# Modulation weights of the start: from four column groups of TensorE to a split between TensorE and VectorE

### Which function is being tuned?

```python
# mod(v) = silu(v) @ w_ada + b_ada, cut into 6 vectors of 2048; the first two are sh (shift) and sc (scale)
sh, sc   = mod(c)[0:2048],     mod(c)[2048:4096]
csh, csc = mod(c_ctx)[0:2048], mod(c_ctx)[2048:4096]
h_lat = rmsnorm(x,   norm_mix_w) * (1 + sc)  + sh
h_ctx = rmsnorm(ctx, norm_mix_w) * (1 + csc) + csh
p_lat, p_ctx = h_lat @ w_in, h_ctx @ w_in        # and all that follows
```

### What does the change do?

`c2` now has two columns instead of 32, and `on_pe` divides the tiles: in even blocks TensorE takes tiles 0, 3, 5 and 7, in odd blocks 1, 4 and 7. All its products go to output rows 0 and 1 of the bank. VectorE takes the other tiles, 4 or 5 of a block: for each of the two pieces and each condition it multiplies 128x512 weights with a condition value per partition and adds to an accumulator `accm`. Two products with `sel` then sum the accumulators over the partitions into the same two rows (`ada_sum`), ScalarE copies two rows instead of 128, and `ada_tr` transposes them.

```diff
+def on_pe(c, k):
+    return k in ((1, 4, 7), (0, 3, 5, 7))[c % 2 == 0]
...
-    c2 = carve3(KT, 32)
+    accm = [[carve(512) for _ in range(2)] for _ in range(2)]
...
         def ada(c, k):                                   # sync: the loads
...
-            S.free("ada", c, k, by=("ada_pe", c, k))
+            S.free("ada", c, k, by=("ada_pe", c, k) if on_pe(c, k) else ("ada_v", c, k, 1))
...
         def ada(c, k):                                   # TensorE
+            if not on_pe(c, k):
+                return
...
             for i in range(2):
-                q = (2 * k + i) % 4
-                ins = mm(bank.t[32 * q:32 * q + 32, :], c2[:, 2 * k + i, :], b[:, i * 512:(i + 1) * 512], k < 2, k > 5)
+                ins = mm(bank.t[0:2, :], c2[:, 2 * k + i, :], b[:, i * 512:(i + 1) * 512], first and i == 0, False)
             ins.then_inc(*up("ada_pe", c, k))
+
+        def ada_sum(c):
+            ps, k = banks[3 + c % 2].t, max(i for i in range(8) if not on_pe(c, i))
+            g.wait_ge(*at("init_v", "sel"))
+            for v in range(2):
+                g.wait_ge(*at("ada_v", c, k, v))
+                ins = mm(ps[0:2, :], sel[:, v, :], accm[c % 2][v], False, v == 1)
+            ins.then_inc(*up("ada_sum", c))
 
         def ada_tr(c):
...
-            for i in range(4):
-                ins = mm(ps[:, 2 * i:2 * i + 2], rows[c % 2][:, i * P:(i + 1) * P], sel)
-            ins.then_inc(*up("ada_pe", "tr", c))
+            turn(lambda i: ps[:, 2 * i:2 * i + 2], lambda i: rows[c % 2][0:2, i * P:(i + 1) * P], 4, ident[0:2, 0:2]).then_inc(*up("ada_pe", "tr", c))
...
         def ada_sum(c):                                  # ScalarE
-            g.wait_ge(*at("ada_pe", c, 7), *(at("ada_pe", "tr", c - 2) if c > 1 else ()))
-            fn(rows[c % 2], banks[3 + c % 2].t, ACT.Copy).then_inc(*up("start_a", "row", c))
+            g.wait_ge(*at("ada_sum", c), *(at("ada_pe", "tr", c - 2) if c > 1 else ()))
+            fn(rows[c % 2][0:2, :], banks[3 + c % 2].t[0:2, :], ACT.Copy).then_inc(*up("start_a", "row", c))
...
+        def ada(c, k):                                   # VectorE
+            if on_pe(c, k):
+                return
+            b, ks = S.buf("ada", c, k), [i for i in range(k + 1) if not on_pe(c, i)]
+            g.wait_ge(*at(S.sem("ada", c, k), "ada", c, k))
+            for i in range(2):
+                for v in range(2):
+                    o, cv = accm[c % 2][v], csil[:, v, 2 * k + i:2 * k + i + 1]
+                    w = b[:, i * 512:(i + 1) * 512]
+                    if len(ks) == 1 and i == 0:
+                        g.wait_ge(*(at("ada_sum", c - 2) if c > 1 else ()))
+                        ins = ts(o, w, cv, None, ALU.mult)
+                    else:
+                        g.wait_ge(*(at("ada_v", c, k, v, 0) if i else at("ada_v", c, ks[-2], v)))
+                        ins = stt(o, w, cv, o, ALU.mult, ALU.add)
+                    ins.then_inc(*(up("ada_v", c, k, v) if i else up("ada_v", c, k, v, 0)))
```

More of the change, by code:

```diff
@@ L613 @@
 SEMS = ("small_in cst_in x_in ctx_in raw0 raw1 raw2 raw3 st0 st1 st2 st3 st4 st5 st6 st7 w0 w1 poolm_in dft1_in dft2_in xres_in "
-        "rc_in rs_in cond0 cond1 am_in stored zero hi lo used pool_mm ada_pe rms_pe tr_pe dt_pe ssd_pe pf_pe hg_pe at_pe "
-        "sum_p sum_v init_v mod_v start_v conv_v dt_v ssd_v pf_v merge_v res_v norm_v ffn_v hg_v at_v mat_v "
+        "rc_in rs_in cond0 cond1 am_in stored zero hi lo used pool_mm ada_pe ada_sum rms_pe tr_pe dt_pe ssd_pe pf_pe hg_pe at_pe "
+        "sum_p sum_v init_v ada_v mod_v start_v conv_v dt_v ssd_v pf_v merge_v res_v norm_v ffn_v hg_v at_v mat_v "
         "cond_a silu_a start_a sq_a conv_a tok_a dt_a ssd_a z_a pf_a gate_a norm_a ffn_a val_a hg_a at_a").split()
@@ L654, in program @@
     csil = near[:, 0:32].rearrange("p (v k) -> p v k", v=2)
+    c2 = near[:, 32:64].rearrange("p (k v) -> p k v", v=2)
     e_eps, h_eps = near[:, 64:65], near[:, 70:71]
     av64 = near[0:64, 65:66]
-    sel = near[:, 66:68]
+    sel = near[:, 66:70].rearrange("p (v w) -> p v w", v=2)
     avec = misc[:, 0:32].rearrange("p (v k) -> p v k", v=2)
@@ L955, in ada @@
         def ada(c, k):
+            if not on_pe(c, k):
+                return
             bank, b = banks[3 + c % 2], S.buf("ada", c, k)
[L957 to L961, removed]
+            S.claim(bank, "adaps", c)
+            S.free("adaps", c, by=("mod_v", "mv_first", c))
+            first = k == min(i for i in range(8) if on_pe(c, i))
+            g.wait_ge(*S.freed("adaps", c), *at("init_v", "c2"), *at(S.sem("ada", c, k), "ada", c, k))
             for i in range(2):
-                q = (2 * k + i) % 4
-                ins = mm(bank.t[32 * q:32 * q + 32, :], c2[:, 2 * k + i, :], b[:, i * 512:(i + 1) * 512], k < 2, k > 5)
+                ins = mm(bank.t[0:2, :], c2[:, 2 * k + i, :], b[:, i * 512:(i + 1) * 512], first and i == 0, False)
             ins.then_inc(*up("ada_pe", c, k))
+        def ada_sum(c):
[5 more added lines that the diff above has]
+            ins.then_inc(*up("ada_sum", c))
         def ada_tr(c):
             ps = banks[3 + c % 2].t
-            g.wait_ge(*at("start_a", "row", c), *at("init_v", "sel"))
-            for i in range(4):
-                ins = mm(ps[:, 2 * i:2 * i + 2], rows[c % 2][:, i * P:(i + 1) * P], sel)
-            ins.then_inc(*up("ada_pe", "tr", c))
+            g.wait_ge(*at("start_a", "row", c), *at("cst_in"))
+            turn(lambda i: ps[:, 2 * i:2 * i + 2], lambda i: rows[c % 2][0:2, i * P:(i + 1) * P], 4, ident[0:2, 0:2]).then_inc(*up("ada_pe", "tr", c))
         def rms_in(v):
@@ L1359, in attend @@
             ins.then_inc(*up("at_pe", "ao", h))
-        run(beats, {"ada": ada, "ada_tr": ada_tr, "rms_in": rms_in, "mm": product, "pool": pooled, "btok": btok, "xtok": xtok, "dt": dt, "ssd": ssd,
+        run(beats, {"ada": ada, "ada_sum": ada_sum, "ada_tr": ada_tr, "rms_in": rms_in, "mm": product, "pool": pooled, "btok": btok, "xtok": xtok, "dt": dt, "ssd": ssd,
                     "pool_fourier": pool_fourier, "ev_res": ev_res, "ctx2": ctx2, "norm2": norm2, "hgrn": hgrn,
@@ L1794, in dve @@
         e.memset(e_eps, EPS).then_inc(*up("init_v", "eps"))
-        e.memset(c2, 0.0).then_inc(*up("init_v", "c2z"))
-        g.wait_ge(*at("silu_a", 1), *at("init_v", "c2z"))
+        e.memset(sel, 0.0).then_inc(*up("init_v", "sel0"))
+        g.wait_ge(*at("init_v", "sel0"))
+        e.memset(sel[:, 0, 0:1], 1.0).then_inc(*up("init_v", "sel1"))
+        e.memset(sel[:, 1, 1:2], 1.0).then_inc(*up("init_v", "sel"))
+        g.wait_ge(*at("silu_a", 1))
         e.tensor_copy(c2[:, :, 0], csil[:, 0, :]).then_inc(*up("init_v", "c20"))
         e.tensor_copy(c2[:, :, 1], csil[:, 1, :]).then_inc(*up("init_v", "c2"))
-        g.wait_ge(*at("cst_in"))
-        e.tensor_reduce(sel, ident.rearrange("p (q c) -> p c q", q=4)[:, 0:2, :], AX.X, ALU.add).then_inc(*up("init_v", "sel"))
+        def ada(c, k):
[14 more added lines that the diff above has]
+                    ins.then_inc(*(up("ada_v", c, k, v) if i else up("ada_v", c, k, v, 0)))
         def norm_in(v):
@@ L2382, in attend @@
             tt(hT[1][:, 8 + h, CTX], sc[:, 0, 0:T], hT[0][:, 8 + h, CTX].bitcast(F32), ALU.subtract).then_inc(*up("at_v", "cat", 8 + h))
-        run(beats, {"norm_in": norm_in, "ada_tr": ada_tr, "ada_h": ada_h, "begin": begin,
+        run(beats, {"ada": ada, "norm_in": norm_in, "ada_tr": ada_tr, "ada_h": ada_h, "begin": begin,
                     "stage": stage, "mod": mod, "ev_dt": ev_dt, "dt": dt, "ev_conv": ev_conv, "ssd": ssd,
```

### What did one profiled run look like?

The page is one execution under the profiler, slowest core; times in us unless marked ns, Lnnn a source line. Parts: engine busy times, 40 slices in busy tenths (PEclk is TensorE's granted clock), DMA queues, the critical chain, the costliest instruction groups (busy, mean ns, idle before and its releaser), DMA issues. The chain is left out here.

```text
span 3391.4 us, 58545 instructions
## 1 busy us (share of the span) xinstructions
PE 3270.3 (96%) x24840; PEld 3058.6 (90%) x24840; DVE 2294.0 (68%) x3280; ACT 1560.1 (46%) x2193; POOL 196.9 (6%) x364
## 2 busy tenths in 40 slices
PE   7989999899999989999999999999999899999999
PEld 4678788699999989999999989998888899999999
DVE  3476666457777877689887666776777677555554
ACT  3445445444444354444444555555455544444443
POOL 0000000000111000000001000101000000000000
PEclk8999999999999999999999999999999999999999
DMA  8632223468889768888787555555544587665565
GB/s 328 250 118 87 69 100 137 161 213 291 294 304 308 261 223 283 284 276 282 270 270 265 189 190 195 206 192 186 192 153 162 196 278 276 194 197 194 194 191 184
DMA packets 202437, 732.94 MB, mean 216 GB/s; under 512 B 23232, under 2 KB 23488, under 8 KB 201664
## 3 DMA queue, kind: packets, MB, share of 16 engines
q1 hardware_dynamic: 151632, 540.70, 46.3%
q0 software_dynamic: 49824, 183.52, 16.2%
q10 hardware_dynamic: 720, 4.98, 0.4%
HBM read 727.01 MB, written 2.10 MB: 215 GB/s over the span
## 5 line engine op out<-in xcount | busy, mean ns | idle before, releaser
L940 PE MATMUL ps<-hT,whi 128*128 128x256 f32 (+1 forms) x11360 | 2151.7, 292 | 0.0
L940 PEld LDWEIGHTS ps<-hT,whi 128*128 128x128 f32 x11360 | 1779.6, 189 | 57.4 <-issue 7.0
L940 PE MATMUL ps<-hT,wlo 128*128 128x256 f32 (+1 forms) x5680 | 1694.6, 298 | 45.2 <-DVE hT L1787 15.0
L1839 DVE TENSOR_TENSOR wlo<-raw,whi 128x1024 fp32r<-128x1024 f32 (+1 forms) x978 | 1175.4, 1207 | 722.6 <-ACT whi L1424 719.5
L1424 ACT ACTIVATE whi<-raw 128x1024 fp32r<-128x1024 f32 (+1 forms) x978 | 1014.5, 1042 | 830.0 <-PE ps L940 821.2
L940 PEld LDWEIGHTS ps<-hT,wlo 128*128 128x128 f32 x5680 | 1079.2, 190 | 107.1 <-issue 67.1
L940 PE MATMUL ps<-t,whi 128*128 128x256 f32 x3136 | 539.7, 278 | 0.0
L940 PEld LDWEIGHTS ps<-t,whi 128*128 128x128 f32 x3136 | 475.2, 189 | 0.2
L940 PE MATMUL ps<-t,wlo 128*128 128x256 f32 x1568 | 437.1, 279 | 7.4 <-DVE wlo L1839 7.4
L940 PEld LDWEIGHTS ps<-t,wlo 128*128 128x128 f32 x1568 | 296.1, 189 | 8.7 <-DVE wlo L1839 8.4
L940 PE MATMUL ps<-t 128*128 128x256 f32 (+5 forms) x1248 | 240.9, 410 | 27.1 <-DMA t<-in_w_ada_s 13.0
(11 more groups left out here) (231 smaller groups left out, 1579.6 us busy)
## 6 DMA issues: line engine op xcount, KB each, us to landing
raw<-in_w_in_s SPq DMA_DIRECT2D x250, 512.0 KB, 4.7
t<-in_w_mod POOLq DMA_DIRECT2D x192, 512.0 KB, 4.8
raw<-in_w_ffn_gu SPq DMA_DIRECT2D x176, 512.0 KB, 5.3
raw<-in_w_gu SPq DMA_DIRECT2D x176, 512.0 KB, 4.6
t<-in_w_ada_r POOLq DMA_DIRECT2D x128, 512.0 KB, 5.3
t<-in_w_ada_s SPq DMA_DIRECT2D x64, 512.0 KB, 6.1
raw<-in_w_out SPq DMA_DIRECT2D x64, 512.0 KB, 4.7
raw<-in_w_ffn_down SPq DMA_DIRECT2D x64, 512.0 KB, 4.6
```

Source lines behind the costliest of these rows:

```text
L940: return e.matmul(o, l, r, start=start, stop=stop)
L1839: tt(lo[:, 0:n], S.buf("raw", p)[:, 0:n], hi[:, 0:n].bitcast(F32), ALU.subtract).then_inc(*up("lo", p))
```

### What were the times without the change?

| | before |
|---|---|
| median of 3 executions | 3393.2 us (3393.14 to 3412.32) |
| the profiled execution: time, span | 3393.2 us, 3391.4 us |
| TensorE (PE) busy in the span | 3270.3 us (96%) |
| VectorE (DVE) busy | 2294.0 us (68%) |
| ScalarE (ACT) busy | 1560.1 us (46%) |
| loads of `w_ada_s` | 64 of 512 KB, 6.1 us from issue to landing |

### Faster or slower?

The edit cost 1.4% of the run time.

After the change the kernel takes 3437.59 us (median of 4 executions, 3429.53 to 3455.32); the kernel before, run beside it, takes 3402.76 us (4 executions, 3393.14 to 3414.11). The ratio is 1.0135 with a 95% interval of 1.0088 to 1.0181: slower by 30 to 62 us. These medians lie 34.8 us apart; the ratio goes by more executions: of 43 on record of the kernel after, the 39 that are not in a slower state run from 3429.22 to 3477.31 us, with a mean 1.0134 times that of the four before. The profiled execution of after has a span of 3444.4 us, that of before 3391.4.

What follows compares the result with a forecast made beforehand. TensorE was taken to bound the kernel over most of the start. Seven blocks at 3.6 us more each (25 us) plus about 5 us for block 0 gave +30 us: 3423 us, range 3404 to 3446.

Steps and rivals of the forecast that it cites:

- main mechanism: In the start's column blocks, putting all products on the same two output rows ends their overlap; TensorE's block grows 3.3 us.
- TensorE's work in a block: TensorE keeps 3.5 tiles (6.3 us) and gains two summing products (1.8 us); its block becomes about 17.3 us.
- Block 0: In block 0 a tile waits on VectorE behind the second normalization, delaying the result of 46.42 us by about 5.
- the round through the engines: Each block passes VectorE, TensorE, ScalarE, TensorE and VectorE in turn, priced at 0.3 us a block.
- VectorE's 16: In a block, VectorE's 4.5 tiles take 12.4 us beside some 3.8 us of splits and subtractions: 16 us, nearly full.
- The period before: In the start before the change, the seven later column blocks follow each other every 13.96 us.
- The rival forecast: A two-column product costs 0.27 us, a quarter of the overlapped pair; the block shrinks by 2.3 us, kernel about 3377 us.

### Why was the prediction right in its direction and wrong in its size?

The prediction was 3423 us, 30 more than before, and it gave a change within 1% more chance (0.54) than a kernel slower by over 1% (0.42). The kernel became slower by 1.35% (0.88 to 1.81), and in the profiled executions it loses 42.2 us in the start, where the 30 were forecast. The main mechanism was the right one; one term of the sum was too small, and another came out right by luck.

**The main cause, which the runs show: TensorE's products of the modulation lost their overlap.** Before, the four products of two tiles wrote to four bands of 32 output rows and ran at once, 1.07 us for the two tiles; all in one band of two rows they take 3.59 us. With VectorE's tiles moved to the front of a block, so that TensorE does not wait for accumulators, the 108 product instructions of the last six blocks took 48.3 us in one band and 19.3 us in four, and the start ended 20.8 us earlier in four. With all tiles left on TensorE in the one band, the start became 58.7 us longer than before the change. The split that was to relieve TensorE takes more than half of the tiles off it and still raises its work from 14.0 to 17.5 us in a full block. The Trainium skill has a rule for this in "TensorE: Matmul & The Clock Gate", in the part on packing small matmuls: products with few output columns run concurrently when their outputs start at different multiples of 32 PSUM partitions. This case's trace agrees: four of them in 1.07 us, against 3.59 in one band.

Taken in the order in which the edits give it back, the 42.2 us are:

| | us a block | us in all |
|---|---|---|
| block 0, whose result finds more work ahead of it on VectorE | | 5.5 |
| for the most part TensorE's waits for VectorE (18.87 to 17.78, VectorE's tiles first) | 1.1 | 7.6 |
| products in one band (17.78 to 14.91, four bands as well) | 2.9 | 20.1 |
| what stays with the split (14.91 to 13.62): VectorE is nearly full (86.28 of 90 us) | 1.3 | 9.0 |

The order matters: with the four bands put back alone the start ended 10.5 us earlier, and not 20. TensorE's tiles then stand apart, and the two products of a lone tile take 1.05 us, as long as the four of two tiles side by side; so the bands took 2.1 us a block off TensorE's work (17.4 to 15.4), and 4.1 (17.1 to 13.1) with VectorE's tiles first, where TensorE's last tiles of a block follow each other. Its waits grew in both steps, by 0.7 and 1.3 us a block, so they are not what made the bands alone worth less.

**TensorE's work in a block: right.** 17.3 us were forecast from 0.9 us for a 512-column product; the trace has 17.5, with 1.81 us for a tile. With all tiles on TensorE in one band, two tiles in 3.59 us and a period of 23.55 us confirm the price.

**Block 0: the size right, by luck.** About 5 us were forecast, for a tile that waits on VectorE behind the second normalization; 5.5 were measured. But no tile of block 0 waits there: VectorE has the last one from 38.8 to 41.5 us, ahead of the normalization, and TensorE transposes the result at 44.41. What waits is the finished result, for VectorE. The tiles of block 0 make the normalization begin 3.4 us later than before (41.41 against 38.02 us), and the first tile of block 1 stands ahead of the result for another 2.1. With no tiles on VectorE the result came at 47.15 us, 0.7 later than before the change and not 5.5.

**The step that failed: the round through the engines, priced at 0.3 us a block.** Both engines were forecast to be nearly full, TensorE at 17.3 us and VectorE at 16, and with 0.3 us for a result's way from VectorE over TensorE and ScalarE back to VectorE the period was put at 17.6. (VectorE's 16 came out as 14.5, 87.2 us in the last six blocks; the 3.8 us in it beside the tiles were all of VectorE's work before, not its splits and subtractions alone.) But the shares alternate: in odd blocks VectorE has five tiles and TensorE three, so TensorE comes to the sums while VectorE still multiplies, and waits 3.0 us in block 5 (0.80 and 2.25); in even blocks TensorE is full with 18.4 us and makes up for nothing. Over the last six blocks it waited 9.2 us for VectorE, 1.5 a block where 0.3 were priced. The mean period is 18.87 us and not 17.6. With VectorE's tiles at the front of the block, the split and the number of products being equal, it fell to 17.78. The rest of the round is no limit by itself: with the order of the change, four bands and half of VectorE's operations TensorE was busy for 87.3 of 90 us. Seven blocks of 1.27 us, 0.2 of it TensorE's own work, are 9 of the missing 12 us.

**The rest.** The period before was taken as 13.96 us for all seven blocks; the mean is 13.62, as the first and the last of the seven took 12.8: 7 x 0.34 = 2.4 us. The rival forecast, a two-column product at 0.27 us and a kernel of 3377 us, fell: one takes 0.9. Nor did 3377 follow from the forecast's own terms: with TensorE down to 11.7 us a block, VectorE's 16 would have set the period.

### What carries over to other kernels?

A product with two output columns took as long here as one with 128 (0.9 us for 512 columns in f32); what makes it cheap is neighbours in other column groups, right beside it in the order of the instructions, so the overlap that is given up is to be priced before products are moved off TensorE. Where two engines share the pieces of one sum, the engine whose part the other has to take in should have the first pieces, and the period is to be added up for each kind of block, not from the mean shares. When one suspected cause is undone and half of its price comes back, compare the engine's own work and its waits before the waits are blamed; here the same four bands were worth 10.5 us with TensorE's tiles apart and 20.8 with them side by side.

### What was not expected of the hardware?

The same stream of products ran at two paces with the granted clock at its full 2.4 GHz (1.00 in both rows below). In the kernel before, from 987 to 1041 us, and in the kernel after, in the same part of the work, from 1032 to 1088 us (start:end, length, busy time of PE, PEld, DVE, ACT, POOL, clock, DMA share, GB/s):

```profile
987.00:1041.00 54.00, 54.00 (x479) 54.00 (x478) 41.67 (x53) 22.60 (x25) 5.81 (x11) 1.00 0.90 303
```

```profile
1032.00:1088.00 56.00, 56.00 (x478) 56.00 (x477) 41.46 (x53) 22.56 (x25) 5.80 (x11) 1.00 0.88 288
```

That is 112.7 and 117.2 ns for a product, with no wait on TensorE in either, and with VectorE's and ScalarE's work as long as before. In this part of the work the profiled execution after lost another 11 us: by the 978 splits of weight pieces on VectorE, which are the same in both traces, it was 42 us late at the end of the start, 39.3 at the 140th (about 766 us before), 50.2 at the 300th (about 1230 us) and 53.0 at the last. So its span is 53 us longer and not 42. Nothing ties it to the change: with four bands again the loss lay elsewhere, 31.8 us late at 1095 us and 48.3 at 1630 (as timed before), the kernel with all tiles on TensorE lost only some 3 us behind the start, and the one with four bands and half of VectorE's operations lost nothing there. It makes the spread of 20 us between executions of one kernel plausible, and it is why the ends of the start were compared here. What causes it stays open.
